# A hybrid decoder layer on eight cores: rows of weights, gates and x at a pitch of 4,864 bytes in device memory

## The chip, the cores and the metric

The kernel runs on the 8 cores of one Trainium2 chip, one program on all of them, each with its own input of x and masks and its own copy of the weights. Cores 0 to 3 are die 0, cores 4 to 7 die 1. The metric is the device time of the slowest core in microseconds. Cores don't talk to one another.

## The reference, cut to what matters

All arrays are float32; the sequence has 512 positions, the model 1,024 channels, the memory 256 tokens.

```python
proj = x @ w_in                                   # 1024 -> 7 * 1024
lru_gate, lru_in, sc_b, sc_c, sc_h, g_lru, g_sc = split(proj, 7)
u = causal_dwconv(lru_in, lru_conv_w) + lru_conv_b
h = rg_lru(u, w_rgate, b_rgate, w_igate, b_igate, lru_lambda)   # scan over positions
y_lru = (gelu(lru_gate) * h) @ w_lru_out
y_sc = (sc_b * causal_dwconv(sc_c * sc_h, sc_conv_w)) @ w_sc_out
merged = sigmoid(g_lru + b0) * y_lru + sigmoid(g_sc + b1) * y_sc
x = layer_norm(ALPHA * x + merged @ w_mix_out, ln1_g, ln1_b)

q, k, v = x @ w_q, mem @ w_k, mem @ w_v           # 4 heads of 256
att = softmax(q @ k.T / 16) @ v
x = layer_norm(ALPHA * x + att @ w_xo, ln2_g, ln2_b)

gate = causal_dwconv(x @ w_ffn_gate, ffn_conv_w) + ffn_conv_b
x = layer_norm(ALPHA * x + (gelu(gate) * (x @ w_ffn_up)) @ w_ffn_down, ln3_g, ln3_b)
```

## The kernel before, in words

Each core computes 64 of the 512 positions. It takes a window of 68 positions for everything but the recurrence, which needs all positions before its own: for the recurrence's input each core multiplies all 512 columns of x.

Every weight is read once by every core, in **tiles** of 128 rows (one for each partition) of 1,024 float32, that is 4,096 bytes a row and 512 KB a tile. There are 184 tiles of weights (`in_stream`), 2 of the recurrence's gates (`in_gates`) and 4 of x (`in_xt`, the last of which comes as two halves of 2,048 bytes a row). A ring of 22 slots in SBUF takes them, and from the 73rd load on 6 more slots (`more`) that the mixer's buffers leave free. A tile's 128 rows of 4,096 bytes follow one another in device memory without a gap, and tiles follow one another as well.

All these loads are issued by SP, in one fixed order, the table `LOADS`; `slots()` assigns a slot to each. `load(at)` (from line 455) waits until the work that read the slot's former tile is done, by the semaphore `tile_done`, which TensorE raises tile by tile, and issues one transfer of 512 KB (line 472); `load_x` (line 477) issues the pieces of x. The transfer raises the slot's own semaphore `stream_loaded` by 16, and the first matmul on a tile waits for that. `place()` gives the slot and the count to wait for. SP does nothing else until the output.

TensorE goes through the tiles in the order of `LOADS`. In the mixer it alternates three passes in float32r for the recurrence (lines 523 to 525, 512 columns each) with tiles of the window (line 509, 68 columns, float32); for the recurrence's tiles, ScalarE (`lw_hi`, line 798) and VectorE (`lw_lo`, line 1004) first split the weights in two parts. Then come the output projections, the attention on 256 memory tokens, and six segments of the feed-forward layer: gate tiles (line 509), up tiles (line 703), their turning (line 712) and down tiles (line 728). The last norm and two stores end the kernel.

The masks, the memory tokens and the last norm's rows are loaded from ScalarE's queue, parameters from SP's; their layout is the same before and after.

On the host, `lay_out()` builds the arrays: `tiles` has the shape (184, 128, 1024), and `pieces()` with `PARTS = 1` hands it on as it is, contiguous.

Of the kernel before, what the change touches and what calls it, by code (L numbers as in the profile page):

```python
# [28 lines left out]
P = 128  # L29
# [36 lines left out]
TW = KC * P  # L66
# [15 lines left out]
def n_lru(c):  # L82
    return N_OF["lru", c]


def n_gate(s):
    return N_FFN + SEG * (3 * s - 1) if s else N_FFN


def n_up(s):  # L90
    return n_gate(s) + SEG


def n_down(s):
    return n_up(s + 1) + SEG if s < NSEG - 1 else N_ALL - SEG
# [5 lines left out]
SLOTS = 22  # L101
MORE = 6
JOIN = 72
PARTS = 1
PW = TW // PARTS
LOADS = ([("x", 0), ("w", 0), ("x", 1), ("x", 2), ("x", 3)] + [("w", t) for t in range(1, 6)]
         + [("g", 0)] + [("w", t) for t in range(6, 22)] + [("g", 1)] + [("w", t) for t in range(22, N_ALL)])

# [24 lines left out]
def place(kind, tile):  # L133

    slot, _, count = RING[LOADS.index((kind, tile))]
    return slot, 16 * PARTS * count

# [39 lines left out]
def build(nc, xt, memt, memn, stream, gates, params, rows, masks, out):  # L179
    with ExitStack() as ctx:  # L180
# [3 lines left out]
        def sem(name):  # L184
            return ctx.enter_context(nc.semaphore(name))
# [95 lines left out]
        stream_loaded = [sem(f"stream_loaded{i}") for i in range(SLOTS + MORE)]  # L281
# [152 lines left out]
        def loaded(kind, t):  # L434

            slot, count = place(kind, t)
            return stream_loaded[slot], count

        def slot_of(i):
            return ring[:, i, :] if i < SLOTS else more[:, i - SLOTS, :]  # L440

        def x_piece(i):

            k0, k1 = X_PIECES[i]
            c0 = k0 % 2 * S
            return at_place("x", k0 // 2)[:, c0:c0 + (k1 - k0) * S]

        def at_place(kind, t):
            return slot_of(place(kind, t)[0])
# [3 lines left out]
        @block.sync  # L453
        def _(sp):
            src = {"w": stream, "g": gates}

            def load(at):
                kind, t = LOADS[at]
                slot, before, _ = RING[at]
                if before is not None:  # L460

                    held, h = LOADS[before]
                    if held == "x":
                        sp.wait_ge(xlo_ready, X_OF_CHUNK[h])
                        sp.wait_ge(xw_ready, X_OF_CHUNK[h])
                    else:
                        sp.wait_ge({"w": tile_done, "g": gwlo_ready}[held], h + 1)
                elif slot == SLOTS:
                    sp.wait_ge(tile_done, n_lru(KC - 1) + 1)
                for i in range(PARTS):  # L470
                    cols = slice(i * PW, (i + 1) * PW)
                    sp.dma_start(slot_of(slot)[:, cols], src[kind][t * PARTS + i]).then_inc(stream_loaded[slot], 16)  # L472

            def load_x(i):
                k0, k1 = X_PIECES[i]
                c0 = k0 % 2 * S
                sp.dma_start(x_piece(i), xt[k0 // 2][:, c0:c0 + (k1 - k0) * S]).then_inc(x_loaded[i], 16)  # L477

            for at in range(len(LOADS)):
                kind, t = LOADS[at]  # L480
                if kind == "x":
                    for i, (k0, _) in enumerate(X_PIECES):
                        if k0 // 2 == t:
                            load_x(i)
                    if t == 3:
                        sp.dma_start(par[:, :], params).then_inc(par_loaded, 16)
                else:
                    load(at)
            for i in range(2):
                sp.wait_ge(y_ready, 2)  # L490
                sp.dma_start(out[:, i * HALF:(i + 1) * HALF], y[i * OWN:(i + 1) * OWN, :]).then_inc(out_stored, 16)
            sp.wait_ge(out_stored, 32)
# [841 lines left out]
def column_tiles(w):  # L1334

    k, m = w.shape
    b = w.reshape(k // P, P, m // P, P).transpose(2, 0, 1, 3).reshape(-1, KC, P, P)
    return b.transpose(0, 2, 1, 3).reshape(-1, P, TW)


def row_tiles(w):

    k, m = w.shape
    return w.reshape(-1, TW // m, P, m).transpose(0, 2, 1, 3).reshape(-1, P, TW)


def lay_out(i):

    a = {k: np.asarray(v) for k, v in i.items()}
    tiles = np.empty((N_ALL, P, TW), a["w_in"].dtype)  # L1350
    lru_gate, lru_in, sc_b, sc_c, sc_h, g_lru, g_sc = (column_tiles(w) for w in np.split(a["w_in"][0], 7, 1))
    for c in range(KC):
        tiles[n_lru(c)] = lru_in[c]
        for what, ws in (("short", (sc_c, sc_h, sc_b)), ("gates", (lru_gate, g_lru, g_sc))):
            for j, w in enumerate(ws):
                tiles[N_OF[what, c] + j] = w[c]
    for n, name in ((N_SCO, "w_sc_out"), (N_LO, "w_lru_out"), (N_MIX, "w_mix_out"), (N_Q, "w_q"), (N_V, "w_v"), (N_XO, "w_xo")):
        tiles[n:n + KC] = column_tiles(a[name][0])

    wkt = a["w_k"][0].T  # L1360
    for hd in range(NH):
        tiles[N_QT + 2 * hd:N_QT + 2 * hd + 2] = column_tiles(wkt[hd * HD:(hd + 1) * HD])
    gate, up, down = (a[n][0] for n in ("w_ffn_gate", "w_ffn_up", "w_ffn_down"))
    for s in range(NSEG):
        f = slice(SEG * s * P, SEG * (s + 1) * P)
        tiles[n_gate(s):n_gate(s) + SEG] = column_tiles(gate[:, f])
        tiles[n_up(s):n_up(s) + SEG] = row_tiles(up[:, f])
        tiles[n_down(s):n_down(s) + SEG] = row_tiles(down[f])

    def pieces(t):  # L1370
        return t.reshape(-1, P, PARTS, PW).transpose(0, 2, 1, 3).reshape(-1, P, PW)

    def chan(v, k=KC):
        return v.reshape(-1, k, P).transpose(2, 0, 1).reshape(P, -1)

    par = np.concatenate([chan(a["lru_conv_w"][0]), chan(a["lru_conv_b"]), chan(a["b_rgate"]), chan(a["b_igate"]),
                          chan(a["lru_lambda"]), chan(a["sc_conv_w"][0]), chan(a["b_merge"][0])]
                         + [chan(a[n]) for n in ("ln1_g", "ln1_b", "ln2_g", "ln2_b")]
                         + [chan(a["ffn_conv_w"][0], FT), chan(a["ffn_conv_b"], FT)], 1)
    mem = a["mem"][0]  # L1380
    shared = {
        "memt": mem.T.reshape(KC, P, NM).transpose(1, 0, 2),
        "memn": mem.reshape(NM // P, P, D).transpose(1, 0, 2),
        "stream": pieces(tiles),
        "gates": pieces(np.concatenate([a["w_rgate"][0], a["w_igate"][0]], 2).transpose(1, 0, 2)
                        .reshape(P, 2, TW).transpose(1, 0, 2)),
        "params": par,
        "rows": np.stack([a["ln3_g"], a["ln3_b"]]).reshape(2, D),
    }
    shared = {k: np.ascontiguousarray(v) for k, v in shared.items()}  # L1390
    x = a["x"][0]
    cores = []
    for c in range(CORES):
        end = OWN * (c + 1)
        window = np.zeros((S, D), x.dtype)
        window[S - end:] = x[:end]

        mask = np.zeros((1, 2 * S + 1), x.dtype)
        mask[0, S - end + 1:S] = 1
        mask[0, S + S - end] = 1  # L1400
        mask[0, 2 * S] = c > 0
        xt = window.T.reshape(KC, P, S).transpose(1, 0, 2)
        own = {"xt": xt.reshape(P, 4, TW).transpose(1, 0, 2)}
        cores.append({**{k: np.ascontiguousarray(v) for k, v in own.items()}, **shared, "masks": mask})
    return cores

# [14 lines left out]
```

## Time and profile before

| | |
|---|---|
| median of 3 runs | 338.64 us (338.46 to 346.57) |
| profiled execution, its own time | 338.82 us |
| its span, slowest core (core 7) | 337.0 us |
| spans of the 8 cores | 333.4 to 337.0 us |
| TensorE busy, core 7 | 310.9 us, 92% |
| VectorE, ScalarE, GpSimd busy | 42%, 38%, 4% |
| moved by DMA | 103.78 MB, 308 GB/s in the mean |

The span is the time from the first to the last instruction of the profiled execution; the run's time is 1.8 us longer than the longest span. L472 is line 472 of the kernel; SPq is SP's queue of DMA issues. `ring<-in_stream` is a transfer of a weight tile from device memory to the ring, `more<-in_stream` one to the six later slots, and "PE ps L509" a matmul of line 509 that writes PSUM. A chain of waits is read in order of time: each piece was released by the one ahead of it, and a DMA piece runs from the issue of the transfer to its landing, so it contains the time in the queue behind others.

### The profile page before, as it was taken

Reading aid. Unit: us, or ns where it says so; the run is one execution under the profiler, and the core shown is the slowest. Engines: PE = TensorE matmul, PEld = TensorE weight load, DVE = VectorE, ACT = ScalarE, POOL = GpSimd, SP = SyncE. Lnnn points to the kernel's source line nnn. Section 1 sums busy time; section 2 is a strip of 40 time slices with the busy share of each in tenths; the row PEclk is TensorE's granted clock in tenths of the full one; section 3 lists DMA queues with packets and bytes.
Section 4 is the critical chain, followed back from the end, with each engine's and each line's share of the span. In section 5 each row is a group of like instructions: output and inputs, shape, how many; then the busy total and the mean of one; then the engine's idle time right before and its main releaser. Section 6 shows DMA issues by size and latency. Waiting matters only on the chain.

```text
span 337.0 us, 9945 instructions; the slowest of 8 cores (333.4 to 337.0 us)
## 1 busy us (share of the span) xinstructions
PE 310.9 (92%) x4482; PEld 266.2 (79%) x4482; DVE 143.0 (42%) x300; ACT 128.6 (38%) x237; POOL 12.6 (4%) x42
## 2 busy tenths in 40 slices
PE   6898879999997998989989999799999999999992
PEld 6676768989887897889889999699997576585751
DVE  2565356678768376781323632310352211202203
ACT  4523727677573737830204521212043311303220
POOL 0052000000000000000001000000020000000000
PEclk9798888888898798999965999899999889888899
DMA  7999999999999999999999999989999999999971
GB/s 209 300 296 307 339 324 302 342 318 317 340 322 313 326 308 328 327 328 335 314 325 327 336 335 328 279 301 272 325 326 292 343 327 325 332 327 315 317 258 31
DMA packets 28601, 103.78 MB, mean 308 GB/s; under 512 B 3216, under 2 KB 3344, under 8 KB 28304
## 3 DMA queue, kind: packets, MB, share of 16 engines
q1 hardware_dynamic: 27808, 100.01, 91.9%
q10 hardware_dynamic: 752, 3.15, 3.1%
q8 instruction: 35, 0.57, 0.7%
q14 instruction: 6, 0.05, 0.0%
HBM read 102.88 MB, written 0.26 MB: 306 GB/s over the span
## 4 chain that ended last, share of the span: by engine, by line
PE 80%; DMA 6%; DVE 5%; issue 3%; SPq 2%; ACT 2%; DVEq 0%
PE ps L509 43%; PE ps L728 7%; PE ps L703 7%; PE ps L523 7%; DMA ring<-in_stream 6%; PE ps L524 6%; PE ps L525 6%; PE ps L712 2%; SPq L472 2%; PE ps L601 1%; DVE hst L1074 1%; SPq L477 1%; DVE binp L1073 0%; DVE mult L1071 0%; DVE mult L1070 0%
## 5 line engine op out<-in xcount | busy, mean ns | idle before, releaser
L509 PE MATMUL ps<-act,ring 128*64 128x68 f32 (+1 forms) x1600 | 79.3, 240 | 3.4 <-issue 2.7
L509 PEld LDWEIGHTS ps<-act,ring 128*64 128x64 f32 (+1 forms) x1600 | 76.8, 153 | 6.5 <-issue 4.5
L509 PEld LDWEIGHTS ps<-xw,ring 128*64 128x64 f32 x1536 | 52.8, 152 | 10.7 <-issue 9.0
L509 PE MATMUL ps<-xw,ring 128*64 128x68 f32 x1536 | 54.7, 239 | 7.0 <-issue 5.5
L523 PE MATMUL ps<-x_hi,lw_hi 128*128 128x512 f32 x64 | 27.5, 430 | 4.6 <-DVE lw_lo L1004 4.4
L525 PE MATMUL ps<-x_hi,lw_lo 128*128 128x512 f32 x64 | 27.1, 424 | 0.0
L524 PE MATMUL ps<-x_lo,lw_hi 128*128 128x512 f32 x64 | 26.9, 421 | 0.0
L523 PEld LDWEIGHTS ps<-x_hi,lw_hi 128*128 128x128 f32 x64 | 13.6, 212 | 9.0 <-DVE lw_lo L1004 3.8
L1036 DVE SCALAR_TENSOR_TENSOR u<-ps,par,u 128x511 f32<-128x511 f32 (+2 forms) x24 | 18.0, 748 | 4.2 <-ACT u L843 3.6
L703 PE MATMUL ps<-ring,act 128*64 128x512 f32 x72 | 18.3, 642 | 0.0
L947 ACT ACTIVATE gs<-ps 128x264 f32<-128x264 f32 (+1 forms) x6 | 2.2, 372 | 36.7 <-PE ps L509 36.7
L1237 DVE TENSOR_SCALAR gs<-gs,edge 128x8 f32<-128x8 f32 x6 | 1.4, 231 | 34.2 <-ACT gs L947 34.2
L525 PEld LDWEIGHTS ps<-x_hi,lw_lo 128*128 128x128 f32 x64 | 13.4, 209 | 2.8
L524 PEld LDWEIGHTS ps<-x_lo,lw_hi 128*128 128x128 f32 x64 | 13.5, 210 | 2.7
L728 PE MATMUL ps<-ring,hf 128*64 128x256 f32 x112 | 14.9, 413 | 0.0
L509 PE MATMUL ps<-act,more 128*64 128x68 f32 (+1 forms) x240 | 14.6, 241 | 0.1
L509 PEld LDWEIGHTS ps<-act,more 128*64 128x64 f32 (+1 forms) x240 | 14.0, 155 | 0.2
L1004 DVE TENSOR_TENSOR lw_lo<-ring,lw_hi 128x1024 fp32r<-128x1024 f32 x8 | 9.8, 1223 | 9.3 <-ACT lw_hi L798 9.3
L728 PEld LDWEIGHTS ps<-ring,hf 128*64 128x64 f32 x112 | 8.2, 147 | 5.7 <-issue 1.9
L703 PEld LDWEIGHTS ps<-ring,act 128*64 128x64 f32 x72 | 5.6, 147 | 8.1 <-issue 8.1
L1229 DVE TENSOR_TENSOR hf<-cg,ps 128x256 f32<-128x256 f32 x6 | 2.5, 421 | 21.0 <-PE ps L712 20.6
L889 ACT ACTIVATE sq<-dev 128x264 f32<-128x264 f32 (+2 forms) x6 | 2.1, 350 | 23.3 <-DVE dev L1157 14.5
(198 smaller groups left out, 457.4 us busy)
## 6 DMA issues: line engine op xcount, KB each, us to landing
ring<-in_stream SPq DMA_DIRECT2D x154, 512.0 KB, 18.8
more<-in_stream SPq DMA_DIRECT2D x30, 512.0 KB, 16.3
ring<-in_xt SPq DMA_DIRECT2D x3, 512.0 KB, 7.8
ring<-in_gates SPq DMA_DIRECT2D x2, 512.0 KB, 18.6
mem_t<-in_memt ACTq DMA_DIRECT2D x1, 1024.0 KB, 10.8
mem_n<-in_memn ACTq DMA_DIRECT2D x1, 1024.0 KB, 15.5
mask<-in_masks ACTq DMA_DIRECT2D x1, 512.5 KB, 10.9
ring<-in_xt SPq DMA_DIRECT2D x2, 256.0 KB, 9.5
```

The costliest lines, as they stand in the source:

```text
L472: sp.dma_start(slot_of(slot)[:, cols], src[kind][t * PARTS + i]).then_inc(stream_loaded[slot], 16)
L477: sp.dma_start(x_piece(i), xt[k0 // 2][:, c0:c0 + (k1 - k0) * S]).then_inc(x_loaded[i], 16)
L509: ins = mm(o[c:c + cols], w[:, c:c + cols], rhs, start=first, stop=last)
L523: mm(o, w[0], t[0], start=first, stop=False)
L524: mm(o, w[0], t[1], start=False, stop=False)
L525: return mm(o, w[1], t[0], start=False, stop=last)
L601: mm(ps[:, bank, 0:N66], ones[:, :], part[:, what, g, :], start=g == 0, stop=False)
L703: last = mm(ps[i * OWN:(i + 1) * OWN, B_U[s % 2], :], x2[:, 2 * j + i, T64], at_place("w", n)[:, i * HALF:(i + 1) * HALF], start=j == 0, s ...
L712: last = mm(ps[:, B_UT, j * OWN:(j + 1) * OWN], up[:, s % 2, j * P:(j + 1) * P], twice[:, :], start=True, stop=True)
L728: last = mm(ps[h * OWN:(h + 1) * OWN, B_DN[i], 0:PART], hf[:, s % 2, j, :], at_place("w", n_down(s) + j)[:, c0:c0 + PART], start=False, st ...
L1004: v.tensor_tensor(dst, raw, hi.bitcast(F32), ALU.subtract).then_inc(ready, 1)
L1036: tap = v.scalar_tensor_tensor(u[:, c % 2, k:S], ps[:, B_IN[c % 2], 0:S - k], col(C_CW + 8 * k, c), u[:, c % 2, k:S], ALU.mult, ALU.add)
```

## The change

The rows of the weight tiles, of the gates and of x are padded on the host from 1,024 to 1,216 float32, that is from 4,096 to 4,864 bytes; the loads read the first 1,024 of each row. `PARTS` and `PW`, by which a tile could be cut in columns, go, and were 1 and 1,024.

```diff
-PARTS = 1
-PW = TW // PARTS
+PITCH = TW + 192
@@ def place(kind, tile):
-    return slot, 16 * PARTS * count
+    return slot, 16 * count
@@ def load(at):
-                for i in range(PARTS):
-                    cols = slice(i * PW, (i + 1) * PW)
-                    sp.dma_start(slot_of(slot)[:, cols], src[kind][t * PARTS + i]).then_inc(stream_loaded[slot], 16)
+                sp.dma_start(slot_of(slot), src[kind][t][:, 0:TW]).then_inc(stream_loaded[slot], 16)
@@ def lay_out(i):
-    def pieces(t):
-        return t.reshape(-1, P, PARTS, PW).transpose(0, 2, 1, 3).reshape(-1, P, PW)
+    def pitched(t):
+        wide = np.zeros((*t.shape[:2], PITCH), t.dtype)
+        wide[:, :, :TW] = t
+        return wide
...
-        "stream": pieces(tiles),
-        "gates": pieces(np.concatenate([a["w_rgate"][0], a["w_igate"][0]], 2).transpose(1, 0, 2)
+        "stream": pitched(tiles),
+        "gates": pitched(np.concatenate([a["w_rgate"][0], a["w_igate"][0]], 2).transpose(1, 0, 2)
                         .reshape(P, 2, TW).transpose(1, 0, 2)),
...
-        own = {"xt": xt.reshape(P, 4, TW).transpose(1, 0, 2)}
+        own = {"xt": pitched(xt.reshape(P, 4, TW).transpose(1, 0, 2))}
```

No instruction of any engine moves: the order and the shapes of all of them are those of before, and each load is still one transfer of 128 rows.

## Rows read from the trace of the kernel before

**Rows 1.** Page, head and part 1: the span; busy time and its share of the span

```profile
span 337.0 us, 9945 instructions; the slowest of 8 cores (333.4 to 337.0 us)
...
PE 310.9 (92%) x4482; PEld 266.2 (79%) x4482; DVE 143.0 (42%) x300; ACT 128.6 (38%) x237; POOL 12.6 (4%) x42
```

**Rows 2.** Page, part 2: DMA busy tenths in 40 slices, and GB/s

```profile
DMA  7999999999999999999999999989999999999971
GB/s 209 300 296 307 339 324 302 342 318 317 340 322 313 326 308 328 327 328 335 314 325 327 336 335 328 279 301 272 325 326 292 343 327 325 332 327 315 317 258 31
```

**Rows 3.** Cores: span and granted clock of core 0, and the medians of the dies

```profile
core 0: 336.8 us, clock 0.936
...
die 0 (median of its cores): 335.7 us, clock 0.945
die 1 (median of its cores): 336.1 us, clock 0.892
```

**Rows 4.** Stretches: busy us by engine, clock, DMA share, GB/s; core 7, then core 3

```profile
0.00:30.50 30.50, 24.16 (x246) 20.30 (x248) 16.28 (x32) 12.22 (x19) 7.04 (x32) 0.93 0.92 272
20.00:120.00 100.00, 92.87 (x1359) 80.69 (x1359) 64.13 (x115) 57.71 (x90) 5.58 (x23) 0.85 1.00 321
223.00:240.00 17.00, 16.98 (x356) 16.35 (x355) 0.86 (x2) 2.27 (x4) 0.00 (x0) 1.00 0.90 281
240.00:320.00 80.00, 79.72 (x1092) 57.32 (x1094) 20.45 (x56) 19.95 (x52) 2.72 (x5) 0.90 1.00 324
...
20.00:120.00 100.00, 92.64 (x1611) 80.75 (x1611) 69.34 (x127) 63.55 (x102) 5.59 (x23) 0.99 1.00 327
240.00:320.00 80.00, 73.21 (x1019) 48.47 (x1020) 14.94 (x43) 20.03 (x49) 0.00 (x0) 0.95 1.00 324
```

**Rows 5.** Core 0, end of the chain of waits: start us, us, what

```profile
290.70 19.63 DMA ring<-in_stream
310.70 17.97 DMA more<-in_stream
328.72 0.68 PE ps L728 x4
```

**Rows 6.** Core 0, TensorE's waits for transfers: us in total, times, longest us

```profile
PE ps L509 <- DMA ring<-in_stream: 3.1, 5, 1.2
...
PE ps L703 <- DMA ring<-in_stream: 2.5, 2, 2.1
...
PE ps L728 <- DMA more<-in_stream: 0.6, 3, 0.3
```

**Rows 7.** Core 7, chain of waits: its one transfer and its last tile matmuls

```profile
9.08 21.30 DMA ring<-in_stream
...
322.99 6.65 PE ps L728 x60
```

**Rows 8.** Core 7, TensorE's waits: us in total, times, longest us

```profile
PE ps L509 <- issue: 8.2, 6, 2.3
...
PE ps L509 <- DMA ring<-in_stream: 1.4, 2, 1.1
```

**Rows 9.** Core 7, the loads of line 472: ns min/median/max of issuing, and landing

```profile
L472 SPq DMA_DIRECT2D ring<-in_stream x154: 327/805/5797, 1.2 to 298.1; - x154
...
DMA to landing us min/median/max: 5.3/18.8/27.1
```

**Rows 10.** Core 7, waits of SP's queue: us in total, times, longest us

```profile
SPq L472 <- PE ps L509: 124.8, 95, 15.5
```

**Rows 11.** Page, part 3: packets, MB, share of 16 engines, by queue

```profile
q1 hardware_dynamic: 27808, 100.01, 91.9%
...
q8 instruction: 35, 0.57, 0.7%
```

**Rows 12.** Core 7, DMA from 80 to 130 us: GB/s in 40 slices

```profile
GB/s 269 321 347 351 370 308 311 302 393 331 347 377 298 328 318 282 295 308 269 370 321 302 305 324 334 393 334 315 301 285 321 298 292 302 288 351 328 233 354 354
```

**Rows 13.** Core 7, DMA issued from 210 to 250 us: KB each, median us to landing

```profile
ring<-in_stream SPq DMA_DIRECT2D x14, 512.0 KB, 8.6
```

## The prediction

> **What bounds the kernel now.** I read the page first, then the cores, the stretches, the chains of a slow-clock and a fast-clock core, and last the waits for transfers. The slowest core's span is 337.0 us [rows 1]; its own execution took 338.82 us, 1.8 us more, and that stands 0.2 us above the median of the runs, 338.64. I put the sum against 337.0 and carry the difference to the median, 1.6 us.
>
> TensorE is busy 92% of the span [rows 1], and the DMA engines are busy 90% or more in 36 of 40 slices, with the first, one in the middle and the last two below [rows 2]. So there are two candidates. The cores tell them apart: those of die 0 were granted a clock of 0.945 and those of die 1 one of 0.892, yet the spans are 335.7 and 336.1 us [rows 3]. A clock 6% higher bought 0.1% of time. Something that doesn't follow TensorE's clock sets the end on die 0, and the stretches name it: from 20 to 120 and from 240 to 320 us core 7 (clock 0.85 and 0.90) and core 3 (0.99 and 0.95) both draw 321 to 327 GB/s at a DMA share of 1.00 [rows 4]. The stream of tiles runs at its own rate.
>
> The two dies meet that rate from different sides. On **core 0** (die 0) the chain of waits ends in 19.63 and 17.97 us of pure transfer, from 290.70 to 328.72 us, before the last four matmuls [rows 5]; its TensorE waits for tiles 3.1 + 2.5 + 0.6 = 6.2 us in total [rows 6]. On **core 7** (die 1) the chain has one transfer in it, 21.30 us from 9.08 to 30.43 us, and at the end it runs through matmuls [rows 7]; TensorE waits for tiles 1.4 us in all [rows 8]. So core 0 ends when its stream ends, core 7 when its matmuls do, and they finish at 336.8 and 337.0 us [rows 1, 3]. The time is the maximum over the cores, so that coincidence decides what the change can be worth.
>
> **The change, part by part.** The order of instructions on every engine is the same, as are the forms of the transfers: 184 tiles of weights, 2 of gates and 5 loads of x, with 128 rows of 4,096 bytes each (2,048 in two of the loads of x). What moves is only where the rows lie in device memory.
>
> *Issuing.* SP issues the same 186 + 5 transfers with one more step in the source's address. One takes 0.8 us at the median on core 7 [rows 9], and SP spends its time waiting for slots (124.8 us behind the tile matmuls alone) [rows 10], so even 0.1 us more on each would be covered. Only the issues at the start, 14 of them ahead of 9.08 us, have no such cover, 1.4 us at that price; but what they issue then stands 21.30 us in the queue of transfers [rows 7], which hides it. I cost it at nothing, and it costs up to 1.4 us if that queue were short.
>
> *Bytes.* The padding of 768 bytes a row is not read, since a tile's load asks for columns 0 to 1023. The 100.01 MB on the queue of tiles [rows 11] stay. Cost nothing.
>
> *Parameters, mem, masks and the norm's rows* keep their layout. Cost nothing.
>
> *The rate of the stream.* This is the one unknown term: all of the 98 MB of tiles come from other addresses. The trace of before has no transfer at such a pitch, so I bound it by the nearest rows. On the queue of tiles, 100.01 MB took 91.9% of 16 engines for 337.0 us [rows 11], which is 20.2 GB/s an engine or 323 GB/s for 16 while they are busy. Upwards: fine slices of 1.25 us reach 393 GB/s [rows 12], 22% over that stretch's 321. Downwards: the first 30.5 us, in which 8 cores start together, ran at 272 GB/s [rows 4], 16% below. Both are this same pitch, so neither is a price of the change; long stretches differ by 2% at most [rows 4]. I take a rate 2% higher as the likeliest value, close to no change: rows at a pitch of exactly 4,096 bytes all start at the same place of a 4,096-byte block, and the new ones start at 16 different ones, which can help a little if reads in flight collide at the memory, while nothing in the trace says that they do. The ends, -16% and +22%, stay for the range as far as chances reach.
>
> What a rate higher by x gives: on core 7 x of the 21.30 us at the start, up to 1.4 us of waits for tiles, and nothing in the middle, since the ring is full there (DMA share 0.90 from 223 to 240 us, [rows 4], and a tile lands 8.6 us after its issue in the median of 210 to 250 us against 18.8 us over the whole span [rows 9, 13]). With x = 2%: 0.4 + 0.2 = 0.6 us. Core 0 gains more, up to its 6.2 us, and falls behind core 7 in the maximum. **Sum: 337.0 - 0.6 = 336.4 us of span, 338.0 us of time.**
>
> What a rate lower by x gives is not capped: the stream runs from 2 to 328 us and core 0 has no slack at its end, so x costs 326x us. Core 7 has 1.7 us of idle DMA (10% of 17 us) and a little over 1 us between the last landing and its use, so it follows about 3 us later. At x = 1% this is 3.3 us, at 3% (a rate of 0.97, 326 / 0.97 - 326) 10.1 us. The change has a small prize and a large stake.
>
> One page of the Trainium skill speaks to this. Core 7's stretches show 321 to 324 GB/s while all eight cores stream [rows 4]. "DMA: Bandwidth & Descriptors", section "Latency and other measured facts", says that large powers of two between rows (512 KiB and more) slow copies, that 4 KiB of padding restored the rate and 192 B did not, and it advises a pad of a few KiB or tiles laid out contiguously. The tiles of before are contiguous, so by that rule they are already in the recommended form and the change gives nothing; no row here has a long pitch to try it. "HBM Reference", section "Specifications (TRN2)", gives about 358 GB/s for each core of a pair; by it the most that the rate could rise is some 10%, which by the sum above is 337.0 - 2.1 - 1.4 = 333.5 us of span.
>
> **Rivals.**
>
> *Faster by over 2%: the stream is held up by collisions between rows at equal offsets.* For it: the first stretch, where all cores and engines start in step, is the slowest (272 GB/s), and slices of 393 exist beside slices of 233 in one saturated stretch [rows 4, 12]. Against it: the middle is steady to 2%. Price at +22%: 21.30 x 0.18 = 3.8 us at the start, 1.4 us of waits, and about half of the 8.2 us in which core 7's TensorE waits for something the profile names only "issue" [rows 8] if that is its instruction stream, fetched by the same DMA engines (0.7% of them, queue q8 [rows 11]). 337.0 - 3.8 - 1.4 - 4.1 = 327.7 of span, 329.3 us. To pass 2% (under 331.9 us) it needs about two thirds of this, so a rate some 15% higher. A milder form, +5 to +10%, gives 1.0 to 2.1 and 1.4 us and some issue time: 335 to 336.5 us of time, within 2%.
>
> *Slower: rows that straddle.* With 4,864 = 19 x 256 bytes, 15 of 16 rows cross a boundary of 4,096 bytes, and a tile that was one run of 512 KB is now 128 runs with gaps of 768. If memory serves whole runs better, each of the 191 loads takes longer. For it: the DMA share is 1.00, so nothing hides it [rows 4]. Against it: each row was a transfer of its own already, and its 4,096 bytes stay one run. It starts to show at 1% (326.0 x 0.01 = 3.3 us: 341.9 us) and passes the 2% mark (345.4 us) at a rate some 2% lower; at 3% the time is 338.64 + 10.1 = 348.7 us, at 5% 355.8 us.
>
> *It moves TensorE's clock instead.* If die 0 gets its tiles sooner, its TensorE works more densely, and its clock may fall towards die 1's: from 20 to 120 us core 7's was 0.85 with TensorE busy 93%, from 240 to 320 us core 3's was 0.95 with TensorE busy 92% and core 7's 0.90 with TensorE busy all of it [rows 4]. Then both dies end like core 7 and nothing is won: 338 to 339.5 us.
>
> *The layout is undone on the way*, so that device memory holds the rows as before: then 338.6 us exactly, within the same case.
>
> **How the numbers follow.** No or little change, with the rate within -1 and +3% and the clock's case and the undone layout taken in: chance 0.52, 337.5 to 342 us. Rate +3 to +13%: 0.22, 333.5 to 337.5 us. Rate above that: 0.07, 329 to 332 us. Rate 1 to 2% lower: 0.05, 342 to 345 us. Lower still: 0.14, 345.4 us and up. What a measurement of this kernel can tell from no change is about 2%, 331.9 to 345.4 us. Faster by over 2% then has 0.07, slower 0.14, and within 0.79. The time is that of the likeliest case, 338.0 us. For the range I leave out most of the case above +13% and of the case of 2% and more lower: 333 to 345 us holds 0.79.
>
> **What would show it.** The GB/s of the stretches from 20 to 120 and 240 to 320 us, now 321 to 327 [rows 4], tell the rate at once; over 335 or under 315 makes the first term wrong. If the rate rises, core 0's chain should lose its 38 us of transfers at the end, core 7's should keep the matmuls, and core 7's stretches with a DMA share under 1.00 should grow. If it falls, the chains of all cores should end in transfers, and TensorE's waits for tiles should grow from 1.4 and 6.2 us. The forecast fails if waits for "issue" turn out to hang on the stream and shrink by several us, or if clocks differ from 0.945 and 0.892 by more than 0.02.

## The result: slower by 1.8%

The changed kernel took 345.52 us at the median of 4 runs (343.74 to 347.25). The ratio to before is **1.0179, with a 95% interval of 1.0138 to 1.022**. The prediction was 338.0 us, between 333 and 345: the time lies outside the range, and the direction was wrong. A fourth run of before beside it took 361.61 us, one of the slow executions that occur whatever the kernel, and moves its median to 342.61 us; the ratio leaves such runs out.

The page of the changed kernel, slowest core 5: span, busy time, DMA share and GB/s in 40 slices, and the tiles' queue. They answer to [rows 1, 2, 11].

```profile
span 343.4 us, 9945 instructions; the slowest of 8 cores (335.6 to 343.4 us)
...
PE 303.1 (88%) x4482; PEld 258.5 (75%) x4482; DVE 142.8 (42%) x300; ACT 128.7 (37%) x237; POOL 12.6 (4%) x42
...
DMA  7999999999999999999999999989999999999921
GB/s 200 298 303 308 313 312 303 323 330 320 329 302 343 314 316 334 323 314 320 320 315 344 309 323 335 321 294 296 322 309 328 321 327 308 303 330 329 333 84 31
...
q1 hardware_dynamic: 27808, 100.01, 91.8%
```

The span grew from 337.0 to 343.4 us, and TensorE is busy 7.8 us less with the same matmuls; this core's clock is higher (0.936; core 7 of before had 0.888). The DMA slices are full as before, and the same packets and megabytes on q1 took 91.8% of 16 engines for a span that is 1.9% longer, so the transfers took longer in themselves: 100.01 MB / (0.918 x 16 x 343.4) = 19.8 GB/s an engine against 20.2.

Cores, as in [rows 3]:

```profile
core 0: 335.6 us, clock 0.957
...
core 5: 343.4 us, clock 0.936
...
die 0 (median of its cores): 337.9 us, clock 0.948
die 1 (median of its cores): 340.2 us, clock 0.942
```

All cores but core 0 got slower; the spans went from 333.4 to 337.0 to 335.6 to 343.4 us. It is not the clock: die 0's is the same (0.948, was 0.945) and die 1's is higher (0.942, was 0.892), and yet die 1 is 4.1 us longer. So the shapes of the two slowest cores below differ for two reasons, the layout and a clock of 0.936 in place of 0.888; what the layout alone does is read from the cores of die 0, whose clock is the same.

Stretches of core 5, as in [rows 4] (busy us of TensorE, its weight loads, VectorE, ScalarE, GpSimd; clock; DMA share; GB/s):

```profile
0.00:30.50 30.50, 24.22 (x223) 20.23 (x225) 14.54 (x29) 12.07 (x19) 7.04 (x32) 0.94 0.94 272
20.00:120.00 100.00, 93.02 (x1572) 80.50 (x1572) 69.31 (x127) 63.82 (x102) 6.13 (x26) 0.98 1.00 317
223.00:240.00 17.00, 16.98 (x347) 16.42 (x347) 0.70 (x2) 2.66 (x5) 0.00 (x0) 1.00 0.94 293
240.00:320.00 80.00, 74.18 (x1108) 53.36 (x1104) 20.60 (x57) 19.96 (x52) 2.72 (x5) 1.00 1.01 320
```

The rate of the saturated stretches is 317 and 320 GB/s, where before it was 321 to 327. The first 30.5 us are as slow as they were, 272 GB/s.

The end of core 5's chain of waits (start us, us, what), as in [rows 5, 7]:

```profile
284.41 21.38 DMA ring<-in_stream
...
308.86 21.31 DMA more<-in_stream
330.22 5.82 PE ps L725 x36
```

Before, the chain of the slowest core ended in matmuls. Now 42.7 us of its end are transfers. That shape is not new, though: all four cores of die 0 of before ended in two transfers as well, core 0 in 38 us of them [rows 5]. What moved is when the last one lands. On cores 0 to 3 it landed at 325.3 to 328.7 us before and at 327.5 to 332.5 us after, 2.6 us later in the mean, and their spans are 2.6 us longer in the mean (335.4 and 338.0 us). Core 2, for one, whose last transfer landed at 328.2 us and whose span was 336.3 us, now lands it at 332.5 us and ends at 340.6 us:

```profile
314.56 17.96 DMA more<-in_stream
```

One more thing is to be seen on core 5: the last piece, 36 matmuls for 5.82 us, begins when a transfer lands at 330.22 us, and needs no further one. The tiles behind it in the order landed in time for their matmuls: what stopped TensorE there was this one tile.

TensorE's waits on core 5 (us in total, times, longest us), as in [rows 6, 8]:

```profile
PE ps L506 <- issue: 12.0, 6, 4.4
...
PE ps L700 <- DMA ring<-in_stream: 2.7, 4, 1.3
PE ps L725 <- DMA ring<-in_stream: 2.2, 1, 2.2
PE ps L506 <- DMA ring<-in_stream: 2.0, 3, 0.9
PE ps L725 <- DMA more<-in_stream: 1.9, 1, 1.9
```

Waits for tiles add up to 2.7 + 2.2 + 2.0 + 1.9 = 8.8 us, where core 7 of before had 1.4 and core 0 had 6.2. At equal clocks they hardly grew: over the four cores of die 0 they were 7.1 us in the mean before (6.2 to 8.2) and are 7.3 us after (5.5 to 10.1), while die 1, whose clock rose from 0.892 to 0.942, went from 0.7 to 8.3 us. Waits for "issue" went from 8.2 to 12.0 us between the two slowest cores, and from 10.0 to 11.0 us in the mean of die 0. A load's time from issue to landing, as in [rows 9]:

```profile
DMA to landing us min/median/max: 6.1/20.0/28.5
```

The median went from 18.8 us (core 7 of before) to 20.0 us (core 5).

**The packets and the increments.** Two numbers can be worked out from the trace's records of DMA packets and of semaphore increments, for all 8 cores: the mean time of a packet of 4,096 bytes, and the time between the first and the last of the 16 increments that a tile's transfer makes, one for each of its shares. Before, they are 200.8 ns and 5.1 us; after, 203.4 ns and 7.4 us. So there are two candidates: the rate (the packets, +1.3%), and the drift of the 16 shares of a tile from one another, since a tile is there only when its last share is.

### The profile page after: what moved, and what is told of

Its sections match the earlier page's. It is cut to its first block, busy times and chain, and to the rows that moved or that the text cites. A ratio compares the mean times of both kernels' runs of the same rounds, so it can differ in the third digit from the quotient of the medians.

```text
span 343.4 us, 9945 instructions; the slowest of 8 cores (335.6 to 343.4 us)
## 1 busy us (share of the span) xinstructions
PE 303.1 (88%) x4482; PEld 258.5 (75%) x4482; DVE 142.8 (42%) x300; ACT 128.7 (37%) x237; POOL 12.6 (4%) x42
## 2 busy tenths in 40 slices
DMA packets 28601, 103.78 MB, mean 302 GB/s; under 512 B 3216, under 2 KB 3344, under 8 KB 28304
## 3 DMA queue, kind: packets, MB, share of 16 engines
q1 hardware_dynamic: 27808, 100.01, 91.8%
## 4 chain that ended last, share of the span: by engine, by line
PE 66%; DMA 16%; DVE 8%; issue 4%; ACT 3%; SPq 1%; DVEq 0%; ACTq 0%
PE ps L506 39%; DMA ring<-in_stream 10%; DMA more<-in_stream 6%; PE ps L520 6%; PE ps L522 5%; PE ps L521 5%; PE ps L725 4%; PE ps L700 3%; PE ps L709 1%; DVE hst L1071 1%; DVE lw_lo L1001 1%; PE ps L598 1%; ACT L811 1%; DVE u L1033 1%; SPq L474 1%
## 5 line engine op out<-in xcount | busy, mean ns | idle before, releaser
L506 PE MATMUL ps<-act,ring 128*64 128x68 f32 (+1 forms) x1600 | 81.3, 240 | 6.5 <-issue 2.4
L506 PEld LDWEIGHTS ps<-act,ring 128*64 128x64 f32 (+1 forms) x1600 | 78.4, 153 | 9.9 <-issue 6.6
L506 PE MATMUL ps<-xw,ring 128*64 128x68 f32 x1536 | 50.1, 227 | 9.6 <-issue 9.6
L506 PEld LDWEIGHTS ps<-xw,ring 128*64 128x64 f32 x1536 | 48.4, 141 | 13.0 <-issue 13.0
L520 PE MATMUL ps<-x_hi,lw_hi 128*128 128x512 f32 x64 | 26.2, 410 | 6.3 <-DVE lw_lo L1001 5.0
L522 PE MATMUL ps<-x_hi,lw_lo 128*128 128x512 f32 x64 | 25.6, 400 | 0.0
L521 PE MATMUL ps<-x_lo,lw_hi 128*128 128x512 f32 x64 | 25.5, 399 | 0.0
L520 PEld LDWEIGHTS ps<-x_hi,lw_hi 128*128 128x128 f32 x64 | 12.3, 193 | 11.0 <-DVE lw_lo L1001 4.1
L725 PE MATMUL ps<-ring,hf 128*64 128x256 f32 x112 | 13.7, 384 | 2.2 <-DMA ring<-in_stream 2.2
L725 PE MATMUL ps<-more,hf 128*64 128x256 f32 x80 | 11.2, 433 | 1.9 <-DMA more<-in_stream 1.9
```

What stands on the lines that cost most here:

```text
L506: ins = mm(o[c:c + cols], w[:, c:c + cols], rhs, start=first, stop=last)
L520: mm(o, w[0], t[0], start=first, stop=False)
L521: mm(o, w[0], t[1], start=False, stop=False)
L522: return mm(o, w[1], t[0], start=False, stop=last)
L725: last = mm(ps[h * OWN:(h + 1) * OWN, B_DN[i], 0:PART], hf[:, s % 2, j, :], at_place("w", n_down(s) + j)[:, c0:c0 + PART], start=False, st ...
```

## The experiments

Full kernels are compared in two ways: by the ratio, and by the **mean span of the undisturbed cores**, which takes every core of every run whose granted clock was 0.925 or more. In the means of the experiments below a core under 0.91 is 5 to 12 us longer, whatever the layout, and hides a loss of 4 us; the mean of 30 to 118 undisturbed cores has a standard error of 0.2 to 0.6 us.

### Where the tiles lie, and how far apart the rows

`e1_tilegap` keeps the change's stride from tile to tile and takes the gaps out of the tile:

```diff
-                sp.dma_start(slot_of(slot), src[kind][t][:, 0:TW])...
+                sp.dma_start(slot_of(slot), src[kind][t][0:P * TW].rearrange("(p f) -> p f", f=TW))...
... (the loads of x in the same way)
-        wide = np.zeros((*t.shape[:2], PITCH), t.dtype)
-        wide[:, :, :TW] = t
+        wide = np.zeros((t.shape[0], STRIDE), t.dtype)          # STRIDE = P * PITCH
+        wide[:, :P * TW] = t.reshape(t.shape[0], P * TW)
```

> Tiles stand at the stride of the change (128 x 4,864 = 622,592 bytes), but a tile's 128 rows follow one another without gaps, each starting on a multiple of 4,096 bytes. Theory A (the rows: they start off multiples of 4,096 and straddle such blocks, and memory serves them less well): no change from before, ratio 1.000 +- 0.004. Theory B (only which addresses follow which from tile to tile, and the larger footprint): the ratio of the change, 1.014 to 1.022. Theory C (the gaps of 768 bytes in what is read): also 1.000, since the run of 512 KB is back.

`e2_p4608`, `e3_p8192` and `e4_p5120` change the pad alone: `PITCH = TW + 128`, `TW + 1024` and `TW + 256`.

> Pitch 4,608 (a pad of 512 bytes, a multiple of 512). Theory A: 7 of 8 rows straddle a multiple of 4,096, against 15 of 16 in the change: ratio 1.014 to 1.020. If it is rather that half of the rows of 4,864 start off a multiple of 512, then 1.000 +- 0.004. Theory C (gaps): a gap of 512 in place of 768 bytes, so two thirds of the loss, about 1.012. Theory B: 1.014 to 1.022.

> Pitch 8,192 (a pad of 4,096 bytes): every row starts on a multiple of 4,096 and straddles none, but half of the memory is skipped. Theory A: ratio 1.000 +- 0.004. Theory C (gaps): the largest loss of the four, 1.03 and more. Theory B: some loss, 1.01 to 1.02.

> Pitch 5,120 (a pad of 1,024 bytes). Theory A: 3 of 4 rows straddle a multiple of 4,096: ratio 1.012 to 1.016. Theory C (gaps): a third more gap than the change, 1.024. Off-512 starts alone: 1.000, as no row starts off a multiple of 1,024.

All on one chip:

```
                 ratio (95% interval)     undisturbed cores: mean us (n)   spread of a tile's increments, us
before           1                        331.6 (118)                      -
tile stride only 1.0002 (0.9922, 1.0082)  331.6 (62)                       3.9
pitch 4,608      1.0170 (1.0014, 1.0327)  336.2 (34)                       7.7
pitch 5,120      1.0087 (1.0011, 1.0162)  334.4 (62)                       5.5
pitch 8,192      1.0134 (1.0021, 1.0247)  335.5 (30)                       9.4
```

The ratios are wide; the cores are clear. Theory B (tile addresses, footprint) falls with 331.6 against 331.6. Every pitch costs, 2.8 to 4.6 us, and neither theory A nor theory C puts them in order: at 8,192 no row straddles anything and the loss is there, and the smallest gap has the largest loss. The layouts with a loss have the wider spreads, though not in the order of the losses.

### The change again, straddling alone, and the stream alone

`e5_after_again` is the change. `e6_offset` has rows without gaps, but every tile begins 768 bytes late, so that all rows straddle a multiple of 4,096: `OFF = 192` and `src[kind][t][OFF:OFF + P * TW]` in the loads of e1.

> The change once more, beside the kernels of this call on one chip. By the first result 1.014 to 1.022. If the gaps of 512 and 1,024 bytes are the same thing (cores at a clock of 0.925 and more were 4.6 and 2.8 us longer there), its undisturbed cores should be 3 to 8 us longer than those of before. Theory D (the 16 DMA engines drift apart): the 16 increments of a tile's semaphore are spread over 7 us and more in the mean, where tiles without gaps have 3 to 5 us, while the mean time of a 4,096-byte packet moves by 1% at most. Theory E (the rate): the packets account for the whole loss, 1.5 to 2%.

> Rows follow one another without a gap at 4,096 bytes, but every tile begins 768 bytes behind a multiple of 4,096, so each row straddles such a boundary, more than the 15 of 16 of the change. Theory A (starts and straddling): a loss as in the change or more, 1.015 to 1.02. Theory C' (what counts is that a tile is one run without gaps): 1.000 +- 0.004, undisturbed cores within 0.7 us of before.

On this chip before had 329.8 us for undisturbed cores (118 of them). The change had **333.8 us** (54), ratio 1.0097 (1.003 to 1.0164), spread 6.1 us and 199.9 ns a packet. The offset had 330.5 us (70), ratio 1.0034 (0.9998 to 1.007), spread 4.4 us. On this chip the change costs 4.0 us on an undisturbed core, less than the first result's 1.8% of the slowest one, and its ratio is below the 1.014 to 1.022 expected. Straddling gives 0.7 us at most, and e11 will take that away too.

Then the stream by itself. SP issues the 190 loads of tiles, with a slot's former landing as the only wait. The kernel leaves out all the computing, no engine reads the tiles, and the output is a stored constant:

```diff
+                if slot in landed:
+                    sp.wait_ge(stream_loaded[slot], landed[slot])
+                landed[slot] = landed.get(slot, 0) + 16
+                source = xt[t] if kind == "x" else src[kind][t]
+                sp.dma_start(slot_of(slot), source).then_inc(stream_loaded[slot], 16)
-        @block.tensor ... @block.scalar ... @block.gpsimd (all of their work)
```

> Computes nothing: only SP's 190 loads of the tiles at pitch 4,096, each waiting for the former landing on its slot of the 28; the output is a stored constant. It tells what the stream takes alone, all cores at once. 99.6 MB at the 321 to 327 GB/s of the full kernel are 305 to 310 us. If the engine's packet time of 159 ns without stalls could be had, it would be 242 us.

> The same at pitch 4,864, to be compared with e7 on the same chip. Theory E (rate): 4.5 to 6 us longer than e7, all of it in the packets. Theory D (drift): the packets add 1% or less, 3 us, and the spread of a tile's increments is larger than in e7; with 22 to 28 transfers outstanding and no one waiting for tiles, drift costs only at the end, so the stream is longer by the last engine's lag, some 3 to 6 us. If e8 is as long as e7, the loss needs the waits between compute and ring.

The stream at 4,096 took **312.01 us (311.75 to 312.94)**, at 4,864 **318.69 us (318.19 to 319.06)**: 6.7 us, or 2.1%, without a single wait of compute in it. Both are a little above what was expected, 305 to 310 us and 4.5 to 6 us more. Here the runs agree within 0.4%, which makes the stream alone a far sharper gauge than the kernel. The mean packet went from 196.2 to 200.2 ns. Each engine moves 190 x 128 / 16 = 1,520 of them, so the packets account for 1,520 x 4.0 ns = 6.1 of the 6.7 us: at this pitch theory E, the rate, accounts for the stream. Theory D's mark is there too (spread 3.7 and 6.9 us), and other pitches, below, will need it.

### What of the pitch costs

`e9_stream_8192` and `e12_stream_4608` are the stream alone at other pads. `e10_stream_pairs` has a pitch of 8,192 as well, but puts the next tile's row in the gap:

```diff
+                whole = xt if kind == "x" else src[kind]
+                source = whole[t // 2][:, t % 2 * TW:(t % 2 + 1) * TW]
+        wide = np.ascontiguousarray(t.reshape(-1, 2, P, TW).transpose(0, 2, 1, 3).reshape(-1, P, 2 * TW))
```

`e11_stream_offset` is the stream alone with the layout of e6.

> The stream alone (as e7: it computes nothing and stores a constant), pitch 8,192. The stream at 4,096 took 312.0 us and at 4,864 318.7 us on another chip, and its packets 196.2 and 200.2 ns. Theory G (the unread gap costs, the more of it the more): half of the memory is gap against 16%, so 325 us and more. Theory P (any pitch other than 4,096 spreads the 16 engines' reads differently, whatever the gap): 316 to 320 us.

> The stream alone, pitch 8,192 too, but the 4,096 bytes between two rows of a tile hold the row of the next tile, which is loaded right behind it: nothing in memory stays unread. Theory G (unread bytes): 312 us, as the stream at 4,096. Theory P (where a tile's rows lie, not what lies between): as e9.

> The stream alone, rows without gaps, each tile starting 768 bytes behind a multiple of 4,096, so all rows straddle one. In the full kernel this gave 1.003 (0.9998 to 1.007) and undisturbed cores 0.7 us longer. Theory A': straddling costs a little by itself, 313 to 314 us. Otherwise 312 +- 0.5 us, and straddling is free.

> The stream alone, pitch 4,608. Theory G: two thirds of the gap of the change, so about 316.5 us, less than 318.7. Theory P: anywhere from 316 to 320 us, perhaps above 318.7, as the full kernel at this pitch had its undisturbed cores 4.6 us longer than those of before, and the change 4.0 us.

Measured, on one chip: 318.73 us (316.41 to 319.68) at 8,192; **322.05 us (321.06 to 322.62) with no byte unread**; 312.18 us (311.96 to 312.40) for the offset; 316.15 us (315.65 to 316.47) at 4,608. Theory G falls: filling the gap does not help, it is worse by 3.3 us, which theory P did not foresee either (it had expected the time of e9). Straddling is free. What remains is theory P, where the rows of one tile lie. On e12 alone theory G would have passed (316.5 us expected).

### One run, or neighbours

Two readings of "without gaps" are left, and two kernels part them. `e13_stream_perm` has the tile as one run of 512 KB and gives neighbouring partitions rows 128 KB apart; `e14_stream_gap4` breaks the run behind every fourth row.

```diff
 e13: pitch 4,096
+                sp.dma_start(slot_of(slot), source.rearrange("(c b) f -> b c f", c=4))...
 e14: groups of four rows, then 3,072 bytes unread
+                source = (xt if kind == "x" else src[kind])[t][:, 0:4 * TW].rearrange("b (c f) -> b c f", c=4)
+        wide = np.zeros((t.shape[0], P // 4, 4 * PITCH), t.dtype)
+        wide[:, :, :4 * TW] = t.reshape(t.shape[0], P // 4, 4 * TW)
```

> The stream alone, pitch 4,096, a tile is one run of 512 KB, but neighbouring partitions take rows 32 rows (128 KB) apart, so no two rows that follow one another in the transfer are adjacent in memory. Theory T (a tile must cover its 512 KB evenly as a whole): as the stream at 4,096, 312 us. Theory N (successive rows must be neighbours): 316 to 322 us, as with pitches.

> The stream alone, groups of four rows without gaps (16,384 bytes), then 3,072 bytes unread: each fourth row lies where the change has it. Theory N: 312 to 313 us. Theory T: as the change, 317 to 319 us.

> The stream of e7 again, on the chip of this call: 312.0 us there, so 311 to 313 us.

> The stream of e8 again: 318.7 us there, so 317.5 to 320 us, 1.8 to 2.3% above e15.

Measured on one chip: **e13 320.43 us (319.20 to 321.31), e14 311.86 us (311.28 to 312.20)**, e15 312.75 us (311.95 to 313.44), e16 318.73 us (317.59 to 319.14). Each fourth row of e14 lies exactly where the change has it, and the loss is gone; e13 is as dense as before and loses more than the change. It is the neighbours: theory N. Groups of two or three rows were not tried, so four is known to be enough and not known to be needed.

The pages of e13 and then e14, span and the tiles' queue (packets, MB, share of 16 engines):

```profile
span 318.0 us, 235 instructions; the slowest of 8 cores (310.1 to 318.0 us)
...
q1 hardware_dynamic: 27520, 99.89, 96.5%
```

```profile
span 310.4 us, 235 instructions; the slowest of 8 cores (307.8 to 310.4 us)
...
q1 hardware_dynamic: 27520, 99.89, 96.8%
```

By these rows the engines of e13's slowest core were busy 0.965 x 318.0 = 306.9 us each in the mean, those of e14's 0.968 x 310.4 = 300.5 us: 6.4 of the 7.6 us between the spans. A 4,096-byte packet took 199.9 ns on the one and 195.8 ns on the other, which is 1,520 x 4.1 ns = 6.2 us of it. These are the slowest cores; over all eight the packets took 198.2 and 196.3 ns, 2.9 us, where the mean spans are 5.3 us apart.

At pitches of 4,608 and 8,192 the packets explain little. The pages of e11 (offset, no gaps) and then of e12 (pitch 4,608), on one chip:

```profile
span 310.2 us, 235 instructions; the slowest of 8 cores (308.3 to 310.2 us)
...
q1 hardware_dynamic: 27520, 99.89, 97.2%
```

```profile
span 314.7 us, 235 instructions; the slowest of 8 cores (310.8 to 314.7 us)
...
q1 hardware_dynamic: 27520, 99.89, 96.1%
```

The engines were busy 301.5 and 302.4 us: 0.9 of the 4.5 us between the spans. The same for every layout, in the mean of the 8 cores of the profiled execution; "closing" is the time from the last moment with 15 or more packets under way to the end of the last packet, worked out from the records of packets:

```
                            mean span us   packet ns   increments us   closing us
e7   4,096                  308.1          196.2       3.7             3.6
e8   4,864                  314.7          200.2       6.9             6.2
e11  4,096, offset          309.3          196.6       3.5             3.5
e12  4,608                  312.4          196.8       8.5             7.3
e9   8,192                  312.6          197.0       9.7             6.7
e10  8,192, next tile       318.4          201.1       10.3            8.7
e15  4,096                  308.8          196.1       3.9             4.3
e16  4,864                  314.8          200.1       7.2             6.6
e13  32 rows apart          314.3          198.2       7.6             5.8
e14  groups of four         309.0          196.3       3.2             2.9
```

The lines stand in three groups, each on one chip: e7 and e8, e9 to e12, e13 to e16. Every layout without neighbours has a longer span, a wider spread of a tile's increments and a longer closing; the four with neighbours agree within 1.2 us of span. The packets are slower at 4,864 (6.1 of 6.6 us), in e10 (6.9 of 9.1 us) and in e13 (3.2 of 5.5 us), but give only 0.3 of 3.1 us at 4,608 and 0.7 of 3.3 us at 8,192. There the closing is 3.8 and 3.2 us longer. So the loss comes in two forms, slower packets and engines that end at different times. They overlap, and no run here tells them apart.

How the rate looks from inside: stretches of e15, pitch 4,096 (us, busy time of VectorE and GpSimd, clock, DMA share, GB/s), and then of e16, pitch 4,864.

```profile
100.00:200.00 100.00, 0.00 (x0) 0.00 (x0) 1.00 1.01 334
200.00:290.00 90.00, 0.00 (x0) 0.00 (x0) 1.00 1.00 334
300.00:305.00 5.00, 0.00 (x0) 0.00 (x0) 1.00 0.20 80
305.00:310.00 5.00, 0.00 (x0) 0.00 (x0) 1.00 0.16 41
```

```profile
100.00:200.00 100.00, 0.00 (x0) 0.00 (x0) 1.00 1.01 326
200.00:290.00 90.00, 0.00 (x0) 0.00 (x0) 1.00 1.01 329
300.00:305.00 5.00, 0.00 (x0) 0.00 (x0) 1.00 1.00 295
305.00:310.00 5.00, 0.00 (x0) 0.00 (x0) 1.00 0.61 211
```

334 against 326 and 329 GB/s in the steady part. And in the closing stretches most engines of e15 are done by 300 us (share 0.20) and those of e16 at about 308 (share 1.00, then 0.61), while in both a few go on until the end: the drift.

### Back to the full kernel, and beyond

`e17_full_gap4` gives the changed kernel the layout of e14, in the loads of weights, gates and x, and computes everything.

> The full kernel, groups of four rows without gaps (16,384 bytes) and 3,072 bytes unread behind each; footprint, tile stride and the place of each fourth row are the change's. Theory N (successive rows must be neighbours): ratio 1.000 +- 0.005, undisturbed cores (clock 0.925 and more) within 0.7 us of before on the same chip, a tile's increments spread over 3 to 5 us. If adjacency mattered for the stream alone only: as the change, cores 4 us longer, ratio 1.01 to 1.02.

The ratio is **1.0033 (0.9994 to 1.0071)**; undisturbed cores 330.3 us (82) against 329.6 (112) of before on that chip, and a tile's increments are spread over 4.0 us. The medians of the dies, for e17 and then for the change (e5), profiled on the same chip:

```profile
die 0 (median of its cores): 330.6 us, clock 0.947
die 1 (median of its cores): 330.1 us, clock 0.957
```

```profile
die 0 (median of its cores): 332.5 us, clock 0.952
die 1 (median of its cores): 332.7 us, clock 0.952
```

The medians are 1.8 and 2.6 us apart in these two profiles, at clocks that differ by 0.006 at most; over all runs the difference is 333.8 - 330.3 = 3.5 us. So adjacency in fours gives back 3.3 of the change's 4.0 us if each is set against its own runs of before, and what is left, 0.7 +- 0.3 us (one standard error) on an undisturbed core, is small and not explained.

`e18_stream_1mb` is the stream alone with two tiles in one load, rows of 8,192 bytes, 95 loads of 1 MB:

```diff
+                two = (ring[:, 2 * slot:2 * slot + 2, :] if 2 * slot < SLOTS
+                       else more[:, 2 * slot - SLOTS:2 * slot - SLOTS + 2, :]).rearrange("p k t -> p (k t)")
+                sp.dma_start(two, array[t]).then_inc(stream_loaded[slot], 16)
```

> The stream alone as 95 loads of two tiles each, rows of 8,192 bytes, all of a load one run of 1 MB. If the length of the run that an engine reads goes on paying beyond four rows of 4,096: 306 to 311 us. If four adjacent rows had it all: 312 +- 1 us.

```profile
span 302.8 us, 133 instructions; the slowest of 8 cores (300.2 to 302.8 us)
...
DMA packets 13841, 99.89 MB, mean 330 GB/s; under 512 B 1552, under 2 KB 1552, under 8 KB 1680
...
q1 hardware_dynamic: 13840, 99.88, 96.8%
```

**305.13 us (304.56 to 306.29)**, 2.2% under the stream at 4,096 (e7) on the same chip. The reading "longer runs go on paying" had expected 306 to 311 us; the time is 0.9 us below that range. There are half as many packets, 13,841. It changes three things at once, the length of a row, the run of four rows and the number of loads, so it doesn't say which of them pays. In the full kernel this was not tried: slots would be freed in pairs, and a first tile would land with its second. So no kernel here beats both.

## Why the prediction was wrong

**The step that failed is the rate of the stream.** It took a rate 2% higher as likeliest. In the full kernel the long stretches of the slowest core fell from 321 and 324 to 317 and 320 GB/s, 1.2%, and the mean packet went from 200.8 to 203.4 ns, 1.3%. The stream alone is 2.0% slower in its packets (196.2 to 200.2 ns). The reason given, that rows that all begin at the same place of a 4,096-byte block might collide, finds no support: pitches that spread the rows' starts cost time (e2, e4, e5, e8, e12), and e14, which spreads its groups over four different starts and keeps the neighbours, gains nothing (311.86 us against 312.75).

**The argument that misled** stands under the rival: each row was a transfer of its own already, and its 4,096 bytes stay one run. Both are true and neither is enough, since e13 and e14 show that a row's neighbours in the transfer matter. The Trainium skill says, on the page "DMA: Bandwidth & Descriptors", section "The descriptor swizzle", that in a transfer over 128 partitions each engine serves four neighbouring partitions at a time. By that, four adjacent rows are 16 KB that one engine reads in succession, and e14, where four were enough, agrees; which engine took which packet is not in the trace, so that part is argued, not shown.

**The rival that ends slower** had the right price, in part by luck, and the wrong mechanism. It put 2% at some 2% of rate, 326x us of it: at 2% that is 338.64 + 6.7 = 345.3 us, and 345.52 were measured. The full kernel's packets slowed by 1.3%, though, which by the same sum is 4.3 us and 342.9 us of time; the rest is how far the slowest core lies above the others (below, "Rate or drift"). And rows that straddle are free (e11: 312.18 us against 312.01 in e7 and 312.75 in e15), and memory between the rows doesn't cost for being unread (e10). The chance of 0.19 for any loss of rate above 1% was too low, and the range's upper end of 345 cut the result off by 0.5 us. Each per cent downwards was priced at 3.3 us and the likely gain at 1 to 3 us in all; with an unknown sign that should have moved the upper end further out.

**What held.** The end is a maximum over cores, and a core bound by the stream has no slack: on cores 0 to 3 the last landing and the span moved by the same 2.6 us. The stream alone lost more, 4.0 ns a packet and 6.7 us, where the full kernel lost 1.9 to 2.6 ns; why it lost less was not looked into. The chains of the slow cores end in transfers, as written for a falling rate. The other sign given for it, longer waits for tiles, did not come at equal clocks (7.1 and 7.3 us on die 0): the end moves because the last tile lands later, and the sum of waits does not show that. Padding is not read: 103.78 MB before and after. Issuing cost nothing that shows: e14 pads as well and is as fast as the stream at 4,096.

**What was read too much into.** Core 7's chain through matmuls came with a clock of 0.89, and the cap on the gain was worked out from it. That both kinds of core ended together was a coincidence of the first executions: there the four undisturbed cores of die 0 ended at 335.4 us in the mean, 1.6 us under core 7's 337.0. On the four chips of the experiments the undisturbed cores of before ended at 329.2 to 331.6 us, and its cores below 0.91 ended 7 to 12 us after them. So the cap would not have held there. Why the undisturbed cores of the first result are 4 to 6 us later than those of the experiments was not looked into. The prediction named clocks more than 0.02 off as a sign of failure, and die 1's were 0.05 off.

**Rate or drift.** At the change's own pitch the slower packets account for most of the loss. On undisturbed cores the change costs about the same in two sets of runs: 4.1 us in the first result (28 cores at 339.5 us, against 335.4 for the four of die 0 in the profiled execution of before, clock 0.936 to 0.950) and 4.0 us in e5. The packets give 203.4 - 200.8 = 2.6 ns, x 1,520 = 4.0 us, in the first; and between e5 (199.9 ns) and e17 (198.0 ns), on one chip, 1.9 ns x 1,520 = 2.9 of 3.5 us. Yet 1% on the packets (199.9 against 198.0 and, in e6, 198.2 ns) with a spread of 6.1 us in e5 meets neither the mark of theory E (1.5 to 2%) nor that of theory D (7 us and more). At other pitches it differs: against e1 (198.9 ns, as long as before) the packets give 2.1 ns or 3.2 us at 5,120 (e4), more than the 2.8 us lost, but only 0.8 ns or 1.2 of 4.6 us at 4,608 (e2) and 1.4 ns or 2.1 of 3.9 us at 8,192 (e3), and in the streams at those two pitches next to nothing (e12, e9). What is shown, then, is that rows without neighbours cost time; how it is shared between slower packets and engines that drift apart depends on the pitch, and stays open. That the slowest core lost 6.4 us in the first result and not 4 goes with the scatter of the cores: after the change the slowest lay 3.6 us above the mean of undisturbed cores (three runs), before it core 7 lay 1.6 us above those of die 0, and in e5 it was 2.5 us.

**A pitch of 8,192.** The stream at a pitch of 8,192 took 318.7 us and without gaps 312.0. The Trainium skill, "DMA: Bandwidth & Descriptors", section "Latency and other measured facts", advises, for large powers of two, a pad of a few KiB or tiles laid out contiguously; in this range of pitches the runs bear out only the second half, and a pad of 4 KiB costs 2%.

## What to carry to other kernels

When a kernel's DMA share is 1.00, where the rows of a tile lie is part of its time even if the bytes, the packets and their sizes stay: keep the rows that neighbouring partitions take adjacent in device memory, and put any padding behind a group of them; groups of four were enough here, smaller ones were not tried. Measure a stream's layout with a kernel that only streams: its runs agreed within 1% and mostly within 0.4%, while the full kernel needed a mean over dozens of undisturbed cores to show 4 us. And where one term is unknown and its gain is capped while its loss isn't, let the range lean to the loss.

## What the runs showed of the hardware that was not expected

- A stream of 99.6 MB on each of eight cores, in loads of 128 rows of 4,096 bytes, takes 312.0 us if the rows of neighbouring partitions are adjacent in memory, all of them or in groups of four. It takes 4.0 us longer at a pitch of 4,608, 6.7 us at 4,864, 6.6 us at 8,192, 9.9 us if the gap there holds the next tile, and 7.7 us with neighbours 128 KB apart in a dense tile.
- The mean packet rises from 196.2 to 200.2 ns at a pitch of 4,864, but only from 196.6 to 196.8 and 197.0 ns at 4,608 and 8,192, where the engines end at more different times instead (closing 7.3 and 6.7 us against 3.5).
- A start 768 bytes behind a multiple of 4,096 costs nothing in the stream (312.18 us).
- Loads of 1 MB with rows of 8,192 bytes ran the same bytes in 305.1 us.
- In the stream alone the 16 shares of a 512 KB load land 3.2 to 3.9 us apart in the mean with adjacent rows and 6.9 to 10.3 us apart without, in a load that takes 1.6 us of the stream's time.
